# First tile's pooling on TensorE by shifted columns, GpSimd's second chunk two issues later, second tile's norm from up group 4

## The edit

- The first tile gets its own program on each engine, `front()`, in place of `first_norm` and `pool(0)`. Windows 4 and 8 are summed by TensorE: for each output half a matmul per shift `j` on the same columns moved left by `j`, accumulated in PSUM, and one with the weights times minus the window (ScalarE makes these, `fneg`). The 16 columns at the sequence's start are written anew from VectorE's edge values (`cut`). The result is divided by the window when it is added to x (`psc0`). Window 16 is scanned by VectorE half by half; window 2 stays as it was. GpSimd makes no sums for this tile.
- ScalarE makes the root of half A ahead of the squares of half B.
- In the other pooling stages GpSimd's `sums(3)` moves from step 1 to step 3.
- `early_steps` of the first tile: one step after groups 4 to 16, then two.

```diff
-                inv[c, tt] = (2.0 if win == 2 else 1.0) / cnt
+                inv[c, tt] = win / cnt
...
-    return 1 if t > 0 or 7 <= j < 13 else 0 if t == 0 and j < 7 else 2
+    return 1 if t > 0 or 4 <= j < 17 else 0 if j < 4 else 2
...
+        fw2 = FT[:, 3104:3104 + hn1w].bitcast(BF16).rearrange("p (c t) -> p c t", c=2)
+        fsum = [FT[:, 776 * (i + 1):776 * (i + 1) + hn1w] for i in range(2)]
+        fedge = U[:, PO + 4 * hn1w + 256:PO + 4 * hn1w + 320].rearrange("p (c t) -> p c t", c=4)
+        fneg = U[:, PO + 4 * hn1w + 320:PO + 4 * hn1w + 1344].rearrange("p (g k d) -> p g k d", g=2, k=2)
...
@@ TensorE
                 e.wait_ge(sqs, nss.up())
                 e.matmul(dst, lhsT=ones[:], rhs=ssum[:, 0:n], start=True, stop=True).then_inc(sem_full[u.p], 1)
-            def first_norm():
+            def front():
                 base, a, mid, en = early_geo(0)
                 nA, nB = mid - a, en - mid
                 uA, uB = B.next(2), B.next(2)
                 for i in range(2):
                     e.wait_ge(sq, nsq.up())
                     stats_part(bank(uA, 512 - nA, 512), uA, dfull, pool_sq(i), nA, i)
-                for i in range(2):
-                    e.wait_ge(sq, nsq.up())
-                    stats_part(bank(uB, 0, nB), uB, dfull, pool_sq(i), nB, i)
+                e.wait_ge(sq, nsq.up())
+                stats_part(bank(uB, 0, nB), uB, dfull, pool_sq(0), nB, 0)
+                nA -= 16
+                z0 = -base
+                s = si.up() - 1
+                pw = sw[s % 2][:, 0:2048].rearrange("p (g k d) -> p g k d", g=4, k=2)
+                us = []
+                def half(g, dd, u, hf, own):
+                    a, n, col = ((0, nA, 512 - nA), (nA, nB, 512))[hf]
+                    win = 2 ** (g + 1)
+                    for kc in range(2):
+                        for j in range(1 if own else win):
+                            w = fneg[:, g - 1, kc, dd * 128:(dd + 1) * 128] if own else pw[:, g, kc, dd * 128:(dd + 1) * 128]
+                            z = e.matmul(pair(u, col, col + n), lhsT=w, rhs=hn1[:, 2 * g + kc, 16 + a - j:16 + a - j + n],
+                                         start=not own and kc == 0 and j == 0, stop=own and kc == 1)
+                    return z
+                def cut(g, dd, u):
+                    col = 512 - nA + z0 - 16
+                    for kc in range(2):
+                        z = e.matmul(pair(u, col, col + 16), lhsT=pw[:, g, kc, dd * 128:(dd + 1) * 128], rhs=fedge[:, 2 * (g - 1) + kc, :],
+                                     start=kc == 0, stop=kc == 1)
+                def means(g, dd, v):
+                    u = P.next()
+                    us.append(u)
+                    e.wait_ge(free[u.p], u.pre)
+                    for a, n, col in ((0, nA, 512 - nA), (nA, nB, 512)):
+                        for kc in range(2):
+                            z = e.matmul(pair(u, col, col + n), lhsT=pw[:, g, kc, dd * 128:(dd + 1) * 128], rhs=v(kc, a, n), start=kc == 0, stop=kc == 1)
+                    z.then_inc(full[u.p], 1)
+                e.wait_ge(sfull[s % 2], 16 * (s // 2 + 1))
+                us += [P.next(), P.next(), P.next()]
+                jobs = ((2, 0), (2, 1), (1, 0))
+                e.wait_ge(n1s, 6)
+                half(2, 0, us[0], 0, False)
+                e.wait_ge(sq, nsq.up())
+                stats_part(bank(uB, 0, nB), uB, dfull, pool_sq(1), nB, 1)
+                for (g, dd), u in list(zip(jobs, us))[1:]:
+                    half(g, dd, u, 0, False)
+                e.wait_ge(ngw, 2)
+                for (g, dd), u in zip(jobs, us):
+                    half(g, dd, u, 0, True)
+                e.wait_ge(pds, 1)
+                for (g, dd), u in zip(jobs, us):
+                    cut(g, dd, u)
+                e.wait_ge(n1s, 13)
+                for (g, dd), u in zip(jobs, us):
+                    half(g, dd, u, 1, False)
+                    half(g, dd, u, 1, True).then_inc(full[u.p], 1)
+                e.wait_ge(pds, 5)
+                for dd in range(2):
+                    means(3, dd, lambda kc, a, n: hn1[:, 6 + kc, 16 + a:16 + a + n])
+                u = P.next()
+                us.append(u)
+                e.wait_ge(free[u.p], u.pre)
+                half(1, 1, u, 0, False)
+                half(1, 1, u, 0, True)
+                cut(1, 1, u)
+                half(1, 1, u, 1, False)
+                half(1, 1, u, 1, True).then_inc(full[u.p], 1)
+                for dd in range(2):
+                    means(0, dd, lambda kc, a, n: fw2[:, kc, 16 + a:16 + a + n])
+                uA, uB = n2use[0] = P.next(2), P.next(2)
+                e.wait_ge(free[uA.p], uA.pre)
+                half_stats(uA, ft_sq(0), 0, nA)
+                e.wait_ge(free[uB.p], uB.pre)
+                half_stats(uB, ft_sq(2), 0, nB)
+                half_stats(uA, ft_sq(1), 1, nA)
+                half_stats(uB, ft_sq(3), 1, nB)
...
-                            e.wait_ge(pdp, 2 * t + 2)
+                            e.wait_ge(pdp, 2 * t)
...
@@ ScalarE
                 squares(pool_sq(0), 0, a, nA)
                 e.wait_ge(xin[1], 16)
                 squares(pool_sq(1), 4, a, nA)
-                e.wait_ge(xin[2], 16)
-                e.wait_ge(dfull[uA.p], uA.f0 + 1)
-                squares(pool_sq(0), 0, mid, nB)
                 e.wait_ge(dfull[uA.p], uA.f0 + 2)
                 root(bank(uA, 512 - nA, 512))
+                e.wait_ge(xin[2], 16)
+                squares(pool_sq(0), 0, mid, nB)
                 e.wait_ge(xin[3], 16)
                 squares(pool_sq(1), 4, mid, nB)
+                e.wait_ge(sfull[0], 16)
+                pw = sw[0][:, 0:2048].rearrange("p (g k d) -> p g k d", g=4, k=2)
+                for g in (2, 1):
+                    e.activation(out=fneg[:, g - 1], in_=pw[:, g], func=AF.Copy, scale=-(2.0 ** (g + 1))).then_inc(ngw, 1)
                 e.wait_ge(dfull[uB.p], uB.f0 + 2)
                 root(bank(uB, 0, nB))
+                a, nA = a + 16, nA - 16
+                us = [P.next() for _ in range(8)]
+                e.wait_ge(free[us[4].p], us[4].rel)
+                squares(ft_sq(0), 4, a, nA)
+                squares(ft_sq(2), 4, mid, nB)
+                uA, uB = P.next(2), P.next(2)
+                e.wait_ge(free[us[7].p], us[7].rel)
+                squares(ft_sq(1), 0, a, nA)
+                squares(ft_sq(3), 0, mid, nB)
+                e.wait_ge(full[uA.p], uA.f0 + 2)
+                root(pair(uA, 0, nA))
+                e.wait_ge(full[uB.p], uB.f0 + 2)
+                root(pair(uB, 0, nB))
...
@@ VectorE
                     e.tensor_copy(carry2[:], h[:, :, en - base - 2:en - base]).then_inc(car, 1)
                     e.wait_ge(car, cr.up())
+            def edges(z0, whole=0.25):
+                win = hn1[:, :, z0 - 16:z0 + 16]
+                a, b = edge
+                e.tensor_tensor(a[:, :, 1:32], win[:, :, 1:32], win[:, :, 0:31], ALU.add).then_inc(psm, 1)
+                e.wait_ge(psm, ps_.up())
+                for k, s, d in ((2, a, b), (4, b, a), (6, a, b)):
+                    e.tensor_tensor(d[:, k:8, 2 * (1 << k // 2) - 1:32], s[:, k:8, 2 * (1 << k // 2) - 1:32], s[:, k:8, (1 << k // 2) - 1:32 - (1 << k // 2)], ALU.add).then_inc(psm, 1)
+                    e.wait_ge(psm, ps_.up())
+                inv = reps[:, rl["invcnt"]:rl["invcnt"] + 128].rearrange("p (c t) -> p c t", c=8)
+                for k in range(4):
+                    s = edge[k % 2]
+                    z = e.scalar_tensor_tensor(emean[:, 2 * k:2 * k + 2, :], s[:, 2 * k:2 * k + 2, 16:32], whole if k == 1 else 1.0, inv[:, 2 * k:2 * k + 2, :], ALU.mult, ALU.mult)
+                z.then_inc(psm, 1)
+                e.wait_ge(psm, ps_.up())
+            def front():
+                base, a, mid, en = early_geo(0)
+                nA, nB = mid - a, en - mid
+                T = en - base
+                z0 = -base
+                uA, uB = B.next(2), B.next(2)
+                def norm(u, t0, n, r):
+                    e.wait_ge(rr, nrr.up())
+                    for c in ALLC:
+                        z = apply(hn1[:, c, t0 - base:t0 - base + n], t0, n, "n1g", 0, c, r)
+                        if c < 7:
+                            n1.up()
+                        z.then_inc(n1s if c < 7 else dfree[u.p], 1)
+                def running(t0, t1):
+                    for i in range(2):
+                        c = 6 + i
+                        first = 0.0 if t0 == 0 else fsum[i][:, t0 - 1:t0]
+                        e.tensor_tensor_scan(fsum[i][:, t0:t1], hn1[:, c, t0:t1], hz[:, c, t0:t1], first, ALU.add, ALU.subtract).then_inc(psm, 1)
+                def less(i, t0, t1):
+                    src = hn1[:, 6 + i, t0:t1]
+                    return e.scalar_tensor_tensor(src, fsum[i][:, t0:t1], 1.0 / 16, src, ALU.mult, ALU.subtract)
+                norm(uA, a, nA, bank(uA, 512 - nA, 512))
+                e.wait_ge(n1s, n1.n)
+                e.wait_ge(dfree[uA.p], uA.rel)
```

(74 more changed lines are left out.)

19 lines of the change are left out of this document (removed).

## The computation

```python
# x: (2, 8192, 1024); four layers; pooling mixer in layers 0 and 1, windowed attention in 2 and 3
h = rmsnorm(x, norm1_g[l])
if l < 2:   # channel groups of 256, windows (2, 4, 8, 16)
    mean = (c - lag) / cnt            # causal mean of the last `win` tokens; cnt = min(t + 1, win)
    x = x + einsum(mean - h, pool_w[l]) * pool_scale[l]      # 256 x 256 per group
else:
    x = x + attention(h, shared k, v) @ w_o + b_o
h = rmsnorm(x, norm2_g[l])
u = conv3(h @ w_up) + conv_b          # 1024 -> 2 x 2816, causal taps
x = x + (silu(gate) * val) @ w_down   # 2816 -> 1024
```

## The kernel as it stood

| | |
|---|---|
| median of the 2 runs shown | 2533.69 us (2533.44 to 2533.94) |
| the profiled execution | 2535.35 us; span of its slowest core (core 0) 2533.8 us |
| spans of the 8 cores | 2519.1 to 2533.8 us |
| busy share of the span | TensorE 94%, VectorE 72%, ScalarE 50%, GpSimd 48% |
| first matmul of the first up stage | 68.19 us |

### One profiled run, no edit

How to read it: one execution, slowest core, us unless ns; L and a number is a source line. 1 busy time by engine, 2 the same in 40 slices (tenths; PEclk the granted TensorE clock), 3 DMA queues, 4 the chain that set the end, 5 groups by cost and what they waited for, 6 DMA issues and landing times.

```text
span 2533.8 us, 45885 instructions; the slowest of 8 cores (2519.1 to 2533.8 us)
## 1 busy us (share of the span) xinstructions
PE 2383.3 (94%) x16262; PEld 1499.7 (59%) x16262; DVE 1836.9 (72%) x2639; ACT 1254.6 (50%) x2050; POOL 1211.8 (48%) x988
## 2 busy tenths in 40 slices
PE   2998998999999999998999999999989999999998
PEld 1555665665665655665566566666656666665665
DVE  6785795786786885857685878668686866868773
ACT  1551551641633624646464665656565654656451
POOL 4354544544552662736373557535364453525340
PEclk9999999999999999999999999999999999999999
DMA  8455565564565656663366367546625664683593
GB/s 202 78 96 98 90 110 92 92 121 88 93 108 93 108 86 114 106 111 69 59 114 123 57 117 122 101 80 116 108 52 101 113 110 79 110 162 66 92 153 95
DMA packets 69503, 258.68 MB, mean 102 GB/s; under 512 B 7328, under 2 KB 16800, under 8 KB 66208
## 3 DMA queue, kind: packets, MB, share of 16 engines
q0 software_dynamic: 56736, 237.69, 54.9%
q1 hardware_dynamic: 12544, 18.04, 2.4%
HBM read 484.98 MB, written 8.39 MB: 195 GB/s over the span
## 4 chain that ended last, share of the span: by engine, by line
PE 69%; DVE 9%; ACT 8%; issue 5%; POOL 5%; DMA 3%; DVEq 0%; ACTq 0%; SPq 0%; POOLq 0%
PE ps L756 41%; PE ps L766 14%; PE ps L628 4%; PE ps L719 3%; PE ps L779 2%; DVE ft L1457 2%; ACT ft L1089 2%; POOL ft L1638 2%; DVE ft L1459 2%; DMA wr<-w_down 2%; PE ps L500 1%; ACT ft L1009 1%; DVE ft L1386 1%; PE ps L656 1%; POOL ft L1640 1%
## 5 line engine op out<-in xcount | busy, mean ns | idle before, releaser
L756 PE MATMUL ps<-h,wr 128*128 128x342 bf16 (+6 forms) x8448 | 1289.4, 314 | 16.6 <-DVE ft L1459 12.2
L756 PEld LDWEIGHTS ps<-h,wr 128*128 128x128 bf16 x8448 | 821.8, 98 | 479.3 <-issue 41.7
L1779 POOL TENSOR_TENSOR G<-ft 128x732 bf16<-128x732 f32 (+5 forms) x264 | 445.7, 1688 | 588.6 <-DVE ft L1459 505.3
L1089 ACT ACTIVATE ft<-ps,vecs_sb 128x732 f32<-128x732 f32 (+5 forms) x528 | 490.8, 937 | 476.7 <-PE ps L756 469.9
L1457 DVE SCALAR_TENSOR_TENSOR ft<-ps,vecs_sb,ft 128x732 f32<-128x732 f32 (+5 forms) x528 | 501.9, 951 | 175.6 <-ACT ft L1089 172.2
L766 PE MATMUL ps<-G,wr 128*128 128x366 bf16 (+9 forms) x3520 | 558.2, 317 | 25.7 <-DMA wr<-w_down 16.8
L1459 DVE SCALAR_TENSOR_TENSOR ft<-ps,vecs_sb,ft 128x732 f32<-128x732 f32 (+5 forms) x528 | 503.3, 953 | 56.1 <-DVE ft L1457 1.4
L766 PEld LDWEIGHTS ps<-G,wr 128*128 128x128 bf16 x3520 | 338.4, 98 | 236.7 <-issue 56.9
L1563 POOL DMA_DIRECT2D wr<-w_up x264 | 154.2, 584 | 247.6 <-PE ps L766 236.1
L1466 DVE TENSOR_TENSOR x_sb<-ps,x_sb 128x366 f32<-128x366 f32 (+6 forms) x192 | 98.7, 521 | 217.2 <-PE ps L766 158.1
L1093 ACT ACTIVATE ft<-ft 128x732 f32<-128x732 f32 (+5 forms) x264 | 208.2, 789 | 89.5 <-DVE ft L1459 87.6
(11 more groups left out here) (101 smaller groups left out, 1940.1 us busy)
## 6 DMA issues: line engine op xcount, KB each, us to landing
wr<-w_up POOLq DMA_DIRECT2D x264, 512.0 KB, 5.9
wr<-w_down POOLq DMA_DIRECT2D x92, 704.0 KB, 8.1
sw<-w_q POOLq DMA_DIRECT2D x12, 1024.0 KB, 9.6
sw<-w_o POOLq DMA_DIRECT2D x12, 1024.0 KB, 9.2
x_sb<-xT SPq DMA_DIRECT2D x2, 2928.0 KB, 12.4
sw<-w_pool POOLq DMA_DIRECT2D x6, 512.0 KB, 9.3
x_sb<-xT SPq DMA_DIRECT2D x4, 752.0 KB, 12.3
yT<-x_sb SPq DMA_DIRECT2D x16, 170.0 KB, 3.4
```

The lines of the kernel that those rows point to most:

```text
L756: z = e.matmul(pair(u, col, col + n), lhsT=uw[:, k, gv, :], rhs=h[:, k, a:a + n], start=k == 0, stop=k == 7)
L1089: e.activation(out=F_of(i)[:, 0:W], in_=pair(u, off + 2, off + 2 + W), func=AF.Identity, bias=vcol("cb", l * 44 + fc), scale=vcol("cw", cw ...
L1779: e.tensor_tensor(G[:, j, 0:W], F_of(i)[:, 0:W], F_of(i + 1)[:, 0:W], ALU.mult).then_inc(mul, 1)
```

## Expected

TensorE was taken as the bound, with removable idle time. Gains of 16.8 + 5.2 + 24.4 = 46.4 us took the profiled 2535.35 us to 2489.0; with the median 1.66 us lower, 2487.3 us, range 2480 to 2498.

## Timing with the edit

The kernel now needs 1.8% less time.

The changed kernel took 2489.19 us (median of 9 runs), the kernel before 2534.41 us (median of 8) beside it on the same chip. The ratio of the means is 0.9818 [0.98, 0.9837], 46.1 us less; the forecast was 46.4 us less, 2487.3 us. How much less depends on the sum taken: the two medians lie 45.2 us apart, and the means 43.7 without one run of 2546.92 us of the kernel before. The profiled execution of the changed kernel took 2488.67 us; its cores span 2479.9 to 2487.0 us (before: 2519.1 to 2533.8), and the rows are of the slowest, core 4. The ratios, and the medians in the experiments, leave out runs in which the cores of a die were granted a lower clock than the others; in two of the experiments some cores had a lower one through a long stretch in most runs, for a reason that stays open, and there the spans of the other cores are compared.

The account below looks back on a forecast made before the run.

Parts of the forecast that it names:

- Part 1: First tile's pooling: both GpSimd chunks leave the chain, work goes to TensorE and VectorE; first up matmul 16.8 us earlier.
- The price of odd columns: First tile's pooling: 48 added matmuls start at an odd column; taken to cost nothing extra, upper bound 7.7 us.
- doubled price: Odd-column matmuls of the first tile's pooling cost twice a matmul, 48 x 0.16 = 7.7 us; result 2495 us.
- The slower-than-before rival: First tile's pooling: odd-column matmuls so dear the gain is lost; at 1.3 us each 2542 us; chance 0.03.
- Lower clock through the pooling: TensorE stays at its lower clock in the first tile's pooling: 2505 us; chance 0.16 shared with dear odd columns.
- The opposite rival: Win over two per cent: clock rises 1.5 us earlier, first up group loses nothing at 0.50; 2482 us; chance 0.17.
- Part 2: First up stage: second tile's norm from group 4 removes TensorE's 3.5 us wait and 1.7 us of low clock; 5.2 us.
- Part 3: Down stages: GpSimd's second chunk behind two issues removes four `w_down` waits, 16.8 us, and low clock behind them; 24.4 us.
- one block later: Rival: the `w_down` stall returns one block later at t = 0 and 1, 2 x 2.1 us; 2491.5 us; within the forecast's 0.64.

Follow-up runs that it names:

- part 1 alone: The changed kernel with the old early steps and GpSimd's second chunk back at step 1; ratio 0.9929 to the kernel before, 18.0 us less.
- the run with the sooner statistics: The changed kernel with the second half's four statistics matmuls ahead of the second 8 of the first 16 shifted matmuls; ratio 0.9831 to the kernel before.

## Review

### Why the prediction was right, and where it was off

**Part 1** (16.8 us forecast). The median core's first up matmul came 16.7 us sooner, core 0's 18.1, core 4's 15.9, and part 1 alone gave 18.0 us (14.2 to 21.8). The forecast's times on the way, against core 4: weights 20.95 / 20.36; `reps`, with which VectorE's edges begin, 21.7 / 20.36; first 16 matmuls done 25.6 / 25.3; first half 31.6 / 31.2; second half 38.9 / 38.6; VectorE's last release 36.9 / 36.3; last update 46.8 / 46.1; first up 51.4 / 50.74. The weights landed 0.6 us early, and the chain stays 0.3 to 0.7 us early to its end. The clock rose behind the first 16 matmuls and the four statistics, at 26.3 us (23.6 to 27.6 by core), where the forecast took 4 us from the landing, some 25 us. The half scans, priced near the low end of the earlier trace rows, took 1.77 and 1.89 us a pair against 1.73 and 1.8. One detail was read too lightly: VectorE was ready 2 us sooner than forecast and then waited 1.77 us for the second root. It lay beside TensorE's work and cost nothing, as the run with the sooner statistics shows.

**The price of odd columns**, taken at nothing with a doubled price as the bound, is nothing: 24 matmuls take 3.83 us with odd starts and without. The slower-than-before rival is out.

**Lower clock through the pooling.** Out: from 26.3 us each matmul takes 0.16 us. By the Trainium skill ("TensorE: Matmul & The Clock Gate", "HAM oscillation — how this bites in real kernels") bursts parted by waits pay the low clock each time. The trace agrees at the start of the up stage, 0.50 from 50.2 us behind waits of 1.48, 0.58 and 0.86 us; from 20.4 to 46 us the pooling had no such waits. The opposite rival, in which the first up group loses none of its 10 us at the lower clock, did not come either: 10.2 us stayed.

**Part 2** (5.2 us). Mis-sized twice, in opposite directions: the up stage gained 6.4 us, of which 1.1 came back as a wait for GpSimd at the first down stage that the forecast did not have. The tile t = 0 gained 4.1 us and the kernel 4.3 (2.0 to 6.6), so that a further microsecond went in the down stage.

**Part 3** (24.4 us). All four waits and their low clock went, and none came one block later; the chunk's cover was real, as moving it further shows. On core 0 the five stages gained 25.8 us. The size for the kernel was less, 20.5 us alone (17.0 to 24.3): in the profiled execution the later stages took longer. Cores 1, 3, 4 and 7 had 6 to 8 us less of these waits to lose. With the whole change the stages t = 0 to 4 last 886 to 887 us on every core (907 to 918 before), so the stages behind them decide which core is last: it is core 4 (2522.7 to 2487.0 us, 35.7 less), and core 0, which was last, gained 51.9 (2533.8 to 2481.9 us).

**The sum.** The forecast set core 0's waits against the kernel's time without asking what the other cores would do. That step was left out, and 46.4 met 46.1 because core 0 gained 5.5 us more than forecast (18.1 to the first up matmul, 30.8 in the five stages where 29.6 was forecast, 3.1 behind them where nothing was), while the slowest place passed to a core that ends 5.1 us later. The three parts alone add up to 42.8 us, and the gain itself is 43.7 to 46.1 us by the sums given with the result. The mechanisms are shown; the agreement to half a microsecond is chance, and the interval (41 to 51 us) is the fair measure.

### What to carry to other kernels

Moving work from the engine on which the chain lies to another pays as long as that one then holds the chain for less time. Whether it holds it is checked by doubling the moved work, which here came back nearly one for one (15.0 of 15.4 us). A DMA issue behind a long compute step in the same engine's program makes the load late by that step (12 us here); moving the step behind the issue is free up to a point that the trace shows. On several cores read the waits of every core, since the gain in time is that of the core that is last afterwards.

### What the runs showed of the hardware

- The granted clock reads 1.00 in this trace from 20.4 to 25.1 us, while 16 matmuls took 4.96 us, 0.31 us each, against 0.16 us from 26.3 us on. In this trace the pace of the matmuls told the level ahead of the first rise, and the clock's column did not.
- A matmul whose moving operand starts at an odd bf16 column runs as one at an even column (medians of 322 and 321 ns, 24 in 3.83 us in both runs).
- Keeping TensorE busy in a gap did not keep its clock up through the stage behind it, in which it worked 0.31 us of each 0.5: the clock fell at 56.0 us instead of 50.2.
- GpSimd's chunk took 8.7 us behind VectorE's sums and 10.4 where the last two of them ran beside it.
- In three profiled executions one core of each pair of neighbours waited 16.8 to 19.4 us for `w_down` and the other 9.8 to 11.9.
